# Sample streams of a hybrid encoder layer on one core: scores and values in 32-column strips, probabilities stationary

### Which function is being tuned?

```python
qa, ka, va, qb, kb, vb = project(rmsnorm(h, g_attn), w_in, pos)
oa = swa(qa, ka, va, a_sinks)                        # 8 heads of 64, window of 128 cached keys
ob = rmsnorm(diff(qb, kb, vb, lam), g_subln) * 0.8   # 4 heads, two softmaxes each, values of 128
h = h + concat([oa, ob]) @ w_out
h = h + cross_attn(rmsnorm(h, g_cross), mk, mv, w_xq, w_xo)   # 4 heads of 256 over 256 memory rows
h = h + square(relu(rmsnorm(h, g_mlp) @ w_up)) @ w_down       # 4,096 hidden
y = rmsnorm(h, g_final)
```

### What was edited?

1. Scores of a "diffs" step: `zd` keeps 32 columns a head. Each head's product goes to its own 32 PSUM rows; nothing accumulates over heads.
2. Values of a "diffs" step: 16 probability columns are the stationary operand, V (128 columns) the moving one; each head writes its own strip, queries by features. The result stays in rows: DVE copies it, 128 x 128, into `o8[x]`, in halves of `gain` and `mix8` that are free then. So one `mix8` group of transposes is left. ACT sums squares by stream (8 operations), POOL's two operations are 8 columns wide, DVE scales by stream (8 operations).
3. The store of the sample rows: one DMA for the sliding-window half and eight for the diff half, each 16 partitions x 4 streams x 128 values. SP waits for all nine.
4. Values of a "crosss" step: 32 probability columns stationary (both streams of the pair), 256 columns of V moving, a strip for each head, stream r into columns 256 r of the bank. DVE then takes each row's own stream by two masked operations (`own_stream`), PE turns the two 128-column blocks back (`turn_back`), and ACT and DVE take the high and low part from there, one iteration later than before.

The diff, cut:

```diff
-        zd = part(2304, DECB, 4, P)
+        zd = part(2304, DECB, 4, 32)
...
-            sp.wait_ge(s_mix8d, 16)
+            sp.wait_ge(s_mix8d, 16 * 9)
...
                 if i == I_LAST + 12:
+                    pool.wait_ge(s_prepev, PREP_NO[("mix8", 0)] + 1)
+                    pool.dma_start(mix_d[SEQ:TOK, 0:512], mix8[:, 0:512]).then_inc(s_mix8d, 16)
                     pool.wait_ge(s_mix8, 1)
-                    pool.dma_start(mix_d[SEQ:TOK, :], mix8).then_inc(s_mix8d, 16)
+                    for hd in range(4):
+                        dst = mix_d[SEQ:TOK, 512 + hd * P:512 + (hd + 1) * P].rearrange("(h b q) d -> h q b d", h=2, q=DECS)
+                        for n in range(2):
+                            pool.dma_start(dst[n], o8_rows[n][32 * hd:32 * hd + DECS]).then_inc(s_mix8d, 16)
...
                 if kind == "crosss":
-                    act.wait_ge(s_av, i + 1)
-                    copy(xt_hi[:, :, SEQ + 32 * x:SEQ + 32 * x + 32],
-                         out_bank(i)[:, 0:256].rearrange("p (k t) -> p k t", k=KD)).then_inc(s_ohi, 1)
+                    act.wait_ge(s_oct, x + 1)
+                    copy(sample_columns(xt_hi, x), turned_back(i)).then_inc(s_ohi, 1)
...
-                        if first <= i - 2 < end:
+                        if first <= i - 2 < end and STEPS[i - 2][0] != "crosss":
                             out_act(i - 2)
 
+                    if first <= i - 3 < end and STEPS[i - 3][0] == "crosss":
+                        out_act(i - 3)
                     if first <= i - 2 < end:
                         turned_out(i - 2)
...
+            def own_stream(i):
+
+                x = STEPS[i][1]
+                o, bank = oc[:, x % 2, :], out_bank(i)
+                dve.wait_ge(s_av, i + 1)
+                row(V.tensor_scalar(o, bank[:, 0:256], side[:, 0:1], None, ALU.mult))
+                V.scalar_tensor_tensor(o, bank[:, 256:512], side[:, 1:2], o, ALU.mult, ALU.add).then_inc(s_oc, 1)
...
                     elif kind == "diffs":
                         for hd in range(4):
-                            mm(s[:, 0, 0:PAST], zd[:, x, hd, :], ktc_diff[x % 2][:, hd, :],
-                               start=(hd == 0), stop=(hd == 3))
+                            mm(s[32 * hd:32 * hd + 32, 0, 0:PAST], zd[:, x, hd, :], ktc_diff[x % 2][:, hd, :],
+                               start=True, stop=True)
...
                     pe.wait_ge(s_vd[x % 2], 32 * (x // 2 + 1))
+                    for kb in range(4):
+                        for hd in range(4):
+                            mm(out[32 * hd:32 * hd + DECS, 0:P], pt[:, 64 * kb + 16 * hd:64 * kb + 16 * hd + 16],
+                               vc_diff[x % 2][:, kb, hd * P:(hd + 1) * P], start=(kb == 0), stop=False)
                     for hd in range(4):
-                        cs = slice(hd * P, (hd + 1) * P)
-                        for kb in range(4):
-                            mm(out[:, 16 * hd:16 * hd + 16], vc_diff[x % 2][:, kb, cs],
-                               pt[:, 64 * kb + 16 * hd:64 * kb + 16 * hd + 16], start=(kb == 0), stop=False)
-                        last = mm(out[:, 16 * hd:16 * hd + 16], vn_diff[x % 2][0:DECS, cs],
-                                  pt[0:DECS, 256 + 16 * hd:256 + 16 * hd + 16], start=False, stop=True)
+                        last = mm(out[32 * hd:32 * hd + DECS, 0:P], pt[0:DECS, 256 + 16 * hd:256 + 16 * hd + 16],
+                                  vn_diff[x % 2][0:DECS, hd * P:(hd + 1) * P], start=False, stop=True)
...
-                        for k in range(KD):
-                            for kb in range(MT):
-                                at = kb * P + 32 * (k // 2) + 16 * r
-                                last = mm(out[:, 32 * k + 16 * r:32 * k + 16 * r + 16],
-                                          v_mem(m, kb)[:, k * P:(k + 1) * P], pt[:, at:at + 16],
+                        for kb in range(MT):
+                            for hd in range(4):
+                                at = kb * P + 32 * hd
+                                last = mm(out[32 * hd:32 * hd + 32, 256 * r:256 * r + 256], pt[:, at:at + 32],
+                                          v_mem(m, kb)[:, 256 * hd:256 * hd + 256],
                                           start=(kb == 0), stop=(kb == MT - 1))
...
+            def turn_back(i):
+
+                x = STEPS[i][1]
+                out = out_bank(i)
+                pe.wait_ge(s_oc, x + 1)
+                for db in range(2):
+                    last = tr(out[:, db * P:(db + 1) * P], oc[:, x % 2, db * P:(db + 1) * P], ident[:, :])
+                last.then_inc(s_oct, 1)
...
                     if i < end:
                         scores(i)
+                    if first <= i - 3 < end and STEPS[i - 3][0] == "crosss":
+                        turn_back(i - 3)
```

More of the change, by code:

```diff
@@ L103 @@
         PREP[STEP_NO[("diff", _h, 0)] - 5 + _g].append((("head", 4 * _h + _g), 7))
-for _g in range(2):
-    PREP[I_LAST + 5 + _g].append((("mix8", _g), 7))
+PREP[I_LAST + 5].append((("mix8", 0), 7))
 for _m in range(DECB + 1):
@@ L250, in build @@
         mix8 = scaled[:, 1, :]
-        mix_t = gain[:, :].rearrange("p (k t) -> p k t", k=KD)
+        mix_t = gain[:, 0:512].rearrange("p (k t) -> p k t", k=4)
+        o8 = [half[:, 512:1024].rearrange("p (b d) -> p b d", b=4)[:, b, :] for half in (gain, mix8) for b in range(4)]
+        o8_rows = [half[:, 512:1024].rearrange("p (b d) -> p b d", b=4) for half in (gain, mix8)]
         kraws = [w_raw[:, n, :].rearrange("p (t n) -> p t n", t=MT) for n in range(2)]
@@ L975, in prep_out @@
                             rows = slice(64 * c, 64 * c + 64)
-                            at = 32 * hd + 16 * c
-                            last = copy(zd[rows, :, hd, at:at + 16],
+                            last = copy(zd[rows, :, hd, 16 * c:16 * c + 16],
                                         blocks[rows, hd, :].rearrange("p (b q) -> p b q", q=DECS), scale=HD ** -0.5)
@@ L1377, in out_dve @@
                 elif kind == "diffs":
-                    last = V.tensor_copy(mix_t[:, 4:8, x * DECS:(x + 1) * DECS],
-                                         bank[:, 0:64].rearrange("p (h q) -> p h q", q=DECS))
+                    last = V.tensor_copy(o8[x], bank[:, 0:P])
                 else:
@@ L1417, in attention @@
                         dve.wait_ge(s_mix8r, 1)
-                        for hd in range(4):
-                            part8 = mix8[:, 512 + hd * P:512 + (hd + 1) * P]
-                            last = V.scalar_tensor_tensor(part8, part8, orstd8[:, hd:hd + 1], subln[:, :],
+                        for b in range(DECB):
+                            last = V.scalar_tensor_tensor(o8[b], o8[b], orstd8[:, b:b + 1], subln[:, :],
                                                           ALU.mult, ALU.mult)
@@ L1442, in attention @@
                                 head_low(PREP_NO[what])
+                    if first <= i - 2 < end and STEPS[i - 2][0] == "crosss":
+                        own_stream(i - 2)
             attention(*PHASES[0])
@@ L1862, in attention @@
                         scores(i)
+                    if first <= i - 3 < end and STEPS[i - 3][0] == "crosss":
+                        turn_back(i - 3)
+                    if i < end:
                         for what, _ in PREP[i][:1]:
```

43 lines of the change are left out of this document (26 added, 17 removed).

### What did one profiled run look like?

One profiled execution on the slowest core, in us unless ns is written; L12 is line 12 of the kernel. 1 busy time (PEld: TensorE's weight loads), 2 busy tenths in 40 slices (PEclk: granted clock), 3 DMA queues, 4 the chain that ended last, 5 costly groups with the idle time before them and its releaser, 6 DMA issues.

```text
span 2052.8 us, 29198 instructions
## 1 busy us (share of the span) xinstructions
PE 1983.6 (97%) x11933; PEld 1797.2 (88%) x11933; DVE 889.2 (43%) x1663; ACT 551.7 (27%) x1193; POOL 181.3 (9%) x357
## 2 busy tenths in 40 slices
PE   6999999989999989999899999999999999999998
PEld 6999997867777669999799999888888899999997
DVE  5745524553433453442232145444444444444445
ACT  4400005743333352220343023111111112111112
POOL 2321120100111130011000010000000000000001
PEclk9999995867787689999988999999999999999999
DMA  8534224022322044061550411111111111111102
GB/s 297 174 94 156 91 69 126 27 91 87 92 77 59 6 146 155 1 246 69 184 200 31 165 42 42 42 42 41 41 41 41 41 41 41 41 41 41 45 26 93
DMA packets 110411, 173.53 MB, mean 85 GB/s; under 512 B 7289, under 2 KB 78457, under 8 KB 110297
## 3 DMA queue, kind: packets, MB, share of 16 engines
q1 hardware_dynamic: 101960, 148.80, 21.6%
q0 software_dynamic: 8352, 23.34, 3.3%
HBM read 140.27 MB, written 32.77 MB: 84 GB/s over the span
## 4 chain that ended last, share of the span: by engine, by line
PE 91%; DVE 2%; DMA 2%; ACT 2%; issue 2%; POOL 1%; SPq 0%; DVEq 0%; ACTq 0%; POOLq 0%
PE banks L1629 24%; PE banks L1605 21%; PE banks L1929 20%; PE banks L1828 3%; PE banks L1700 2%; PE banks L1793 2%; PE banks L1730 2%; PE banks L1852 2%; PE banks L1820 2%; PE banks L1746 2%; PE banks L1743 2%; PE banks L1812 2%; PE banks L1742 2%; PE banks L1840 2%; PE banks L1755 1%
## 5 line engine op out<-in xcount | busy, mean ns | idle before, releaser
L1605 PE MATMUL banks<-w_hi,xt_hi 128*128 128x256 f32 x1352 | 381.6, 282 | 9.6 <-DVE w_lo L1195 6.6
L1605 PE MATMUL banks<-w_lo,xt_hi 128*128 128x256 f32 x1352 | 378.4, 280 | 0.0
L1605 PE MATMUL banks<-w_hi,xt_lo 128*128 128x256 f32 x1352 | 378.4, 280 | 0.0
L1629 PE MATMUL banks<-xt_hi,w_hi 128*128 128x384 f32 x960 | 323.2, 337 | 0.0
L1629 PE MATMUL banks<-xt_hi,w_lo 128*128 128x384 f32 x960 | 322.7, 336 | 0.0
L1629 PE MATMUL banks<-xt_lo,w_hi 128*128 128x384 f32 x960 | 322.6, 336 | 0.0
L888 ACT ACTIVATE w_hi<-w_raw 128x2048 fp32r<-128x2048 f32 x61 | 116.9, 1916 | 612.4 <-PE banks L1605 285.1
L1605 PEld LDWEIGHTS banks<-w_hi,xt_hi 128*128 128x128 f32 x1352 | 255.4, 189 | 10.7 <-DVE w_lo L1195 7.2
L1605 PEld LDWEIGHTS banks<-w_lo,xt_hi 128*128 128x128 f32 x1352 | 255.4, 189 | 0.0
L1605 PEld LDWEIGHTS banks<-w_hi,xt_lo 128*128 128x128 f32 x1352 | 255.2, 189 | 0.0
L1533 DVE TENSOR_TENSOR h<-h,banks 128x512 f32<-128x512 f32 x288 | 192.0, 684 | 108.2 <-PE banks L1929 106.7
(11 more groups left out here) (180 smaller groups left out, 2506.1 us busy)
## 6 DMA issues: line engine op xcount, KB each, us to landing
w_raw<-in_w_up SPq DMA_DIRECT2D x16, 1024.0 KB, 5.3
w_raw<-in_w_down SPq DMA_DIRECT2D x16, 1024.0 KB, 4.9
w_raw<-in_w_in SPq DMA_DIRECT2D x9, 1024.0 KB, 5.4
w_raw<-in_w_xkv SPq DMA_DIRECT2D x8, 1024.0 KB, 7.9
attn<-in_cache_diff_k SPq DMA_DIRECT2D x8, 1024.0 KB, 5.5
attn<-in_cache_diff_v SPq DMA_DIRECT2D x8, 1024.0 KB, 5.2
w_raw<-in_cache_mem_k SPq DMA_DIRECT2D x16, 512.0 KB, 7.7
scaled<-mix_d SPq DMA_DIRECT2D x9, 512.0 KB, 4.7
```

The costliest lines, as they stand in the source:

```text
L1605: last = mm(ps[q % 4][:, 0:UC], xt[:, k, tok:tok + P], w[:, k, :], start=(k == 0 and n == 0), stop=(k == KD - 1 and n == 2))
L1629: last = mm(out, w[:, k, :], xt[:, k, tok:tok + CH], start=(k == 0 and n == 0), stop=(k == KD - 1 and n == 2))
```

### How long did it take before?

| | us |
|---|---|
| median of 3 runs | 2047.08 |
| lowest, highest | 2040.4, 2084.34 |
| the profiled execution | 2054.58 |
| its span, first to last instruction | 2052.8 |
| mean granted TensorE clock, share of 2.4 GHz | 0.928 |

### What happened to the run time?

Faster: a run takes 5.0% less time than it did.

The changed kernel takes 1952.91 us in the median of ten runs (1934.27 to 1978.81), the kernel before 2056.49 us in ten runs beside it. The ratio is 0.9498, with an interval of 0.9438 to 0.9558. The prediction was 1933 us, a factor of 0.9441, with a range of 1903 to 1976. The profiled execution took 1957.58 us (span 1955.8, mean granted clock 0.944), against 2054.58 us before.

The account below looks back on a forecast made before the run. PE was taken to bound the mixed and cross parts. The terms summed to -114.8 us on 2054.58, a factor of 0.9441, which on the 2047.08 us median gave 1933 us; range 1903 to 1976, own range 1915 to 1952.

Parts of the forecast that it names:

- rival (a): Diff values: weight loads don't hide behind 128 moving columns, a block costs 4.9 us; 1955 us in all, chance 0.10.
- Cross values, -29.9 us: Cross part: each of four values blocks falls to 1.90 us, 29.9 us less than the 37.5 before (28 to 31).
- Diff scores, -29.4 us: Mixed part: eight score stretches fall from 42.2 us to 1.6 us each, 29.4 us less.
- Diff values, -51.7 us: Mixed part: eight values blocks fall from 69.3 us to 2.2 us each, 51.7 us less.
- Clock behind the cross blocks, -9.1, and turn_back, +3.8: Cross part: PE work behind four blocks regains full clock, 9.1 us less; transposes and copy stall add 3.8 us.
- Clock of other work in the mixed part, -13 us: Mixed part's remaining PE work: some of its low-clock time goes, 13 us less (bounds -15 and 31.6).
- New waits, +10 us: Mixed part: waits hidden by longer values and scores come out, 1.25 us a stream, 10 us more (0 to 30).
- Store and scales, +4.5 us: Behind the mixed part: POOL's nine stores delay a diff output's scale, wider operations add about 1 us; 4.5 us more.
- Loads don't appear in front of PE: Stream loads need 110 GB/s, under half of rates seen; PE waiting for a memory load would show the prediction wrong.
- Rival (d): Strips of the new forms run one after another, nothing gained, additions stay; about 2070 us, chance 0.02.
- (b): Mixed part: the relief turns into waits of 30 us and the clock stays low; 1976 us, chance 0.16.
- (c): Mixed part: all goes at full rate, the clock gives 31.6 us, no new waits; 1904 us, chance 0.10.

Follow-up runs that it names:

- the three parts alone: Only the diff scores, only the diff values with their stores, or only the cross values changed against the kernel before: 2052.39, 2005.61 and 2029.71 us.
- the one-strip kernel: The changed kernel with all four heads written to the first 32 columns, streams' results left out: 2017.9 us, ratio 0.9705 to the kernel before.

### Why was the prediction right, and where its terms were off?

The time was 1% over the forecast and inside the range of 1903 to 1976; it lay 0.9 us above the forecast's own range (1915 to 1952), next to the price of rival (a), 1955 us. The total alone could not tell the two apart; the blocks do. The direction and the mechanism held, several terms did not. By its steps, from the two first profiles where nothing else is said:

- *PE bounds both parts, work taken from it shows in the time.* Held: the three parts alone save 26, 21 and 13 us of work, and the whole change saves their sum.
- *Cross values, -29.9 us.* Measured 37.5 to 7.5, -30.0; the block, put at 1.9 us, takes 1.87.
- *Diff scores, -29.4 us.* Measured 42.2 to 10.2, -32.0. The step that was off is the 0.41 us gap of the earlier trace rows, which I added to each block. A score stretch is 1.04 us at full rate: 0.82 us of long pieces and 0.2 us for everything else. There is no room for that gap. The eight short pieces, put at 0.3 to 0.5 us, take 0.16 (479.69 to 479.85).
- *Diff values, -51.7 us.* Measured 69.3 to 13.8, -55.5. I took the value near 59 ns a piece of the earlier trace rows; the pieces take 33 ns, near the lower bound of 1.0 us with a third of a microsecond over it. So the cost follows the moving columns even with 128 of them, and rival (a) is refuted. The first profile is the best case: the four-profile means are 68.4 and 15.8 us, -52.6.
- *Clock behind the cross blocks, -9.1, and turn_back, +3.8.* Together -5.3; the cross part without its blocks gained 34.4 - 30.0 = 4.4 us. The stall that I put at 0.65 us is 0.52.
- *Clock of other work in the mixed part, -13 us.* Too large. Outside of the touched blocks the half-rate time fell from 56.6 to 50.8 us, worth 3 us, and in the four-profile means it did not fall at all (44.4 and 47.4 us). Nearly all of the low clock that could go lay in the blocks themselves: 63.1 of the 69.3 us of values were at half rate.
- *New waits, +10 us.* Too large. PE's idle time in the mixed part went from 11.7 to 14.5 us. Another 2.5 us of the part I can't place. These two terms were both wrong and took each other out: -3 expected, +2.4 measured.
- *Store and scales, +4.5 us.* The wait that I named grew by 3.3 us (3.4 put); the part is 5.5 us longer in the first profile and 5.2 in the mean over four. That this meets the forecast is in part luck: its half-rate time rose from 29.9 to 35.2 us in the mean, which is worth 2.6 of the 5.2 us and was no term of the step.
- *Loads don't appear in front of PE.* Missed in part, and it was one of my signs of being wrong: PE waits 0.60 us for a key tile at 966.42 in the first profile after, and in the second 2.35 and 1.73 us. The cross part moved 158 GB/s in the first. The kernel before has such a wait too, 1.29 us at 1005.93 in its first profile and under 0.3 us in the others.

This wait stands in the second profile of the changed kernel (timeline of PE):

```profile
957.76 0.63 PE L1727 MATMUL banks<-ident,w_raw 128*128 128x128 f32 x4 [2.35 <-DMA w_raw<-in_cache_mem_k]
```

The touched parts sum to -114 us in the first pair of profiles, as forecast (-114.8); that some terms missed in opposite directions helped, and so did the pair: in the means over four profiles each they give 107 us. There the mixed part outside of the touched blocks is 6 us longer, where the forecast had it 3 us shorter.

Of the 20 us between forecast and result, 9 come from the median before, 2047.08 us in three runs and 2056.49 in ten (times 0.9441), and 11 from the factor. The 107 us alone would be a factor of 0.948 on 2056.49 us. That this is near the measured 0.9498 is no proof, as the first part, which no term covers, is 19 us longer in these profiles and their spans differ by 92 us in the mean, not by 104 as the medians do.

Rival (d) was priced at 2070 us. It took for granted that products one after another at the old cost mean the old clock. The kernel that does just that took 2018 us, faster than the kernel before. So my price for the other side lacked the clock that came with the new form of the products; the same omission made my expectation for that run too slow. Rivals (b) and (c) each had one half of what happened: the clock outside the blocks hardly rose, and hardly any waits came.

### What carries over to other kernels?

Where a product has few live rows, make them the stationary part and let the long side move: here that cut the half-rate time even where it saved no work (1916 against 1909 us, and 3% faster), and strips beside each other then made the blocks 3.4 to 3.8 times shorter. Keep work (span times granted clock) and half-rate time apart when comparing runs: the first repeats within 3 us and adds up over the parts of a change, the second lay between 257 and 381 us for the same code. And before a stage's length goes into a sum, read it from more than one execution.

### What did the runs show of the hardware?

- Weight loads of 16 columns, 97 ns each in the row of L1854, hide behind one another in four strips: 40 pieces of 128 moving columns in 1.33 us are 33 ns apart, and in one strip 114 ns. A single matmul of the cross values has the same median duration in both kernels, 379 ns; only the spacing tells the strips.
- The Trainium skill (TensorE: Matmul & The Clock Gate, Part 3, What overlaps and what doesn't) has a weight load overlap running matmuls only when the row group differs. The trace speaks against it for column strips: all four share their rows, and 33 ns is a third of one load.
- The gap of the earlier trace rows did not come back at its 0.41 us, though a score stretch of 1.04 us begins and ends with a change from 128 to 32 columns. The Trainium skill (TensorEngine Tiling (Array Packing), Tiling Modes) says that such a change drains TensorE. The trace agrees and gives it a size: from the start of the last transpose at 478.60 to that of the first score piece at 478.81 pass 0.20 us, where transposes follow each other 0.11 us apart, so the change costs some 0.1 us. The weight load of that piece starts with it and not 0.11 us ahead, as the loads of the transposes do. A values block has a third such change inside, where pieces over 128 rows give way to pieces over 16 (477.79 to 477.99, 0.20 us again); the prediction counted two.
- In the mixed part PE was busy 95% of the time at a granted clock of 0.73 in the first profile of the kernel before, 94% at 0.95 in the one-strip kernel, and 91% at 0.81 in the first profile of the changed kernel.
